# State space stage: a gate half behind every second step of the state scan instead of every fourth

**Profile.** How to read it: one execution, slowest core, us unless ns; L and a number is a source line. 1 busy time by engine, 2 the same in 40 slices (tenths; PEclk the granted TensorE clock), 3 DMA queues, 4 the chain that set the end, 5 groups by cost and what they waited for, 6 DMA issues and landing times.

```text
span 2127.7 us, 38878 instructions
## 1 busy us (share of the span) xinstructions
PE 2035.3 (96%) x15876; PEld 1913.6 (90%) x15876; DVE 1058.9 (50%) x1662; ACT 800.9 (38%) x1138; POOL 133.0 (6%) x206
## 2 busy tenths in 40 slices
PE   7999999898997999999999999999999999999996
PEld 6999888787885566799999999999999999999996
DVE  4444587853562455555644444444444444444443
ACT  5222333242342566654333332323323233233343
POOL 1023000000001122000011000000000000000011
PEclk9999999999997999999999999999999999999998
DMA  7656544455456999646655454554545454554443
GB/s 181 193 152 169 128 119 122 124 144 146 121 198 248 405 374 373 190 148 180 203 148 148 141 155 139 143 168 143 156 129 170 140 155 131 151 167 143 145 131 109
DMA packets 556659, 363.42 MB, mean 171 GB/s; under 512 B 69905, under 2 KB 535266, under 8 KB 555714
## 3 DMA queue, kind: packets, MB, share of 16 engines
q1 hardware_dynamic: 475810, 312.95, 47.8%
q10 hardware_dynamic: 76976, 39.68, 7.0%
q0 software_dynamic: 3760, 9.28, 1.4%
HBM read 344.14 MB, written 22.32 MB: 172 GB/s over the span
## 4 chain that ended last, share of the span: by engine, by line
PE 61%; issue 3%; DVE 1%; ACT 1%; DMA 1%; SPq 1%; POOL 0%; POOLq 0%; DVEq 0%; ACTq 0%
PE bank L278 56%; PE bank L1826 1%; PE bank L1803 1%; PE bank L1862 1%; PE bank L1794 1%; PE bank L1835 1%; DVE w_lo L254 0%; DMA arena<-in_cache_kv_dram 0%; DMA actF<-y_scratch 0%; PE bank L1906 0%; SPq L1272 0%; PE bank L1809 0%; PE bank L1894 0%; SPq L1273 0%; ACT w_hi L249 0%
## 5 line engine op out<-in xcount | busy, mean ns | idle before, releaser
L278 PE MATMUL bank<-hx,w_hi 128*128 128x320 f32 x3072 | 676.3, 309 | 1.5 <-DVE w_lo L254 1.5
L254 DVE TENSOR_TENSOR w_lo<-w_raw,w_hi 128x2048 fp32r<-128x2048 f32 (+2 forms) x222 | 463.9, 2090 | 347.3 <-ACT w_hi L249 347.2
L278 PE MATMUL bank<-act,w_hi 128*128 128x320 f32 x2432 | 537.0, 310 | 3.2 <-DVE w_lo L254 2.4
L278 PEld LDWEIGHTS bank<-hx,w_hi 128*128 128x128 f32 x3072 | 513.7, 188 | 1.9 <-issue 1.8
L249 ACT CAST w_hi<-w_raw 128x2048 fp32r<-128x2048 f32 (+2 forms) x222 | 385.7, 1738 | 319.6 <-PE bank L278 308.3
L278 PE MATMUL bank<-hx,w_lo 128*128 128x320 f32 x1536 | 474.6, 309 | 0.0
L278 PEld LDWEIGHTS bank<-act,w_hi 128*128 128x128 f32 x2432 | 405.9, 188 | 4.7 <-DVE w_lo L254 3.1
L278 PE MATMUL bank<-act,w_lo 128*128 128x320 f32 x1216 | 375.7, 309 | 0.0
L278 PEld LDWEIGHTS bank<-hx,w_lo 128*128 128x128 f32 x1536 | 288.3, 188 | 0.0
L727 PE MATMUL bank<-actr,half_hi 128*128 128x320 f32 x1024 | 236.6, 320 | 17.8 <-DVE half_lo L698 17.6
L278 PEld LDWEIGHTS bank<-act,w_lo 128*128 128x128 f32 x1216 | 228.2, 188 | 0.0
(11 more groups left out here) (388 smaller groups left out, 1758.5 us busy)
## 6 DMA issues: line engine op xcount, KB each, us to landing
arena<-in_cache_kv_dram SPq DMA_DIRECT2D x120, 512.0 KB, 7.0
w_raw<-in_w_gate_dram SPq DMA_DIRECT2D x44, 1024.0 KB, 5.2
w_raw<-in_w_up_dram SPq DMA_DIRECT2D x44, 1024.0 KB, 5.2
w_raw<-in_w_down_dram SPq DMA_DIRECT2D x64, 704.0 KB, 4.6
half_raw<-in_w_in_dram ACTq DMA_DIRECT2D x61, 512.0 KB, 4.2
w_raw<-in_w_in_dram SPq DMA_DIRECT2D x20, 1024.0 KB, 5.1
w_raw<-in_w_glu_dram SPq DMA_DIRECT2D x32, 512.0 KB, 5.0
w_raw<-in_w_out_dram SPq DMA_DIRECT2D x16, 1024.0 KB, 5.7
```

Of the source, the lines that this page charges most:

```text
L254: nc.vector.tensor_tensor(w_lo[s][:, 0:job.kt * job.width], raw[s][:, 0:job.kt * job.width], w_hi[s][:, 0:job.kt * job.width].bitcast(F32) ...
L278: mm = pe.matmul(bank[:, 0:NT], w[s][:, at:at + P], x[:, kk, :], start=first and k == 0 and m == 0, stop=final and k == job.kt - 1 and m == 2)
```

**Timings so far.**

| | before |
|---|---|
| median of three runs | 2129.71 us |
| profiled execution, its own time | 2129.5 us |
| its span | 2127.7 us |
| TensorE busy (matmul) | 2035.3 us, 96% |
| VectorE busy | 1058.9 us, 50% |
| ScalarE busy | 800.9 us, 38% |
| TensorE's share of the chain that ended last | 61% |

**Computes.**

```python
z = _rmsnorm(x, g_mix) @ w_in          # its last 2 * D_MODEL columns: the merge gates mg
...
xr = jnp.einsum('btgc,gpc->btgp', uf, bbr)
xi = jnp.einsum('btgc,gpc->btgp', uf, bbi)
...
_, _, hr, hi = lax.associative_scan(_cplx_affine_combine, (a_r, a_i, xr, xi), axis=1)
...
y = (jnp.einsum('btgp,gcp->btgc', hr, c_re) - jnp.einsum('btgp,gcp->btgc', hi, c_im)
     + d_skip.reshape(SSM_NGROUPS, SSM_GROUP) * uf)
...
m = jax.nn.sigmoid(mg[:, :, 0]) * ya + jax.nn.sigmoid(mg[:, :, 1]) * yb
```

**Modification.** Sixteen halves run during the scan instead of eight, one behind every second step, and the eight output parts are followed by 2, 2, 1, 1, 1, 1, 1, 1 halves instead of 3, 3, 2, 2, 2, 2, 2, 2. `SCAN` is 31, so `SCAN // 2 + 1` is 16. The number of halves in the stage stays 48.

```diff
-        PART_D = (3, 3, 2, 2, 2, 2, 2, 2)
+        PART_D = (2, 2, 1, 1, 1, 1, 1, 1)
...
                 taps(0)
                 taps(1)
-                for _ in range(8):
+                for _ in range(SCAN // 2 + 1):
                     D()
...
                 keep_taps(0)
                 keep_taps(1)
-                for _ in range(8):
+                for _ in range(SCAN // 2 + 1):
                     D()
...
                 for n in range(SCAN):
                     state_step(Ha[:, n], ea[:, n], Ha[:, n + 1])
-                    if n % 4 == 3:
+                    if n % 2:
                         D()
                 D()
```

**Effect.** The kernel needs nearly the same time, 0.37% more.

The changed kernel takes 2140.62 us (median of 20 runs, 2131.91 to 2145.93) against 2131.67 us for the kernel before (20 runs, 2126.59 to 2140.37). The ratio, estimated from all the runs, is 1.0037, 95% interval 1.0027 to 1.0046: slower by 0.37%, or 7.9 us (the two medians alone give 1.0042). The profiled execution took 2137.59 us with a span of 2135.8 us, 8.1 us more than the span before. TensorE's busy time over the whole span hardly moved (2036.6 us against 2035.3 us). That sum does not tell where the loss lies, since a matmul at the lower clock counts as busy for longer; the stretches of this stage do.

What follows compares the result with a forecast made beforehand. TensorE was taken to bound the stage, idling in the scan and full behind it. Scan 20 us later, 15 us given back, so 5 us slower, plus 3 us for the clock: 2138 us, range 2128 to 2145.

Steps and rivals of the forecast that it cites:

- clock term: Taps and outputs behind five new TensorE gaps: about a microsecond's loss each from a lower granted clock, taken as 3 us.
- 5 us from moving the halves: Scan and output parts together: scan ends about 20 us later, parts give back 15 us, so 5 us slower.
- the scan would take the halves at TensorE's pace: State scan: eight more halves of 3.64 us, 29.1 us, fill 9.0 us of idling; scan ends about 20 us later.
- the middle parts would keep their pitch and only gain a gap: Parts going from two halves to one: pitch stays about 10.8 us, TensorE gains a gap of some 3.6 us each.
- parts 1 and 2 give back 11 us and the last part 3.6 us: Output parts behind the scan: first two fall to the 10.8 us pitch, giving about 11 us; last gives 3.6.
- part 7 gives nothing: Next-to-last output part: going from two halves to one, it keeps its pitch of about 10.8 us.
- tables and transfers closing up to TensorE's own work: Rival, output parts: six shrink by up to 3.6 us more, kernel ends near 2113 us; chance of faster 0.07.

**Why the prediction was right in its mechanism, mis-sized in its clock term, and lucky in its sum.**

**The main cause, outright.** Behind the scan TensorE goes through eight output parts; in each it multiplies the part's outputs, then one or more gate halves, then the taps, which need new tables from VectorE. The change took one of two gate halves from the four middle parts (3 to 6), where a half is free. The pitch of these parts is set by a chain that begins with the outputs of a part (copies, ScalarE's rounding, VectorE's split, six table instructions, 7.3 us) and ends with the taps; two halves on TensorE just fill it. With one half TensorE stood still for 3.58 us in each part, the granted clock fell from 1.00 to 0.50 at each of the four gaps, and all or some of the taps and outputs behind it ran at half the clock. The four parts became 6.0 us longer although they held 14 us less work, while the scan had grown by 17.4 us. With the gaps filled by matmuls that nobody reads the ratio to before was 0.9996 (0.9982 to 1.0010) instead of 1.0037; with the four halves put back it was 0.9971 (0.9957 to 0.9985).

The forecast was 2138 us, 8 us more than before: 5 us from moving the halves, 3 us from the clock. Measured were 2140.62 us, by the ratio 7.9 us more than before, slower as forecast.

**That the scan would take the halves at TensorE's pace: right, 2.6 us too dear.** It was put at 20 us later: 29.1 us for eight halves of 3.64 us, less 9.0 us of idling. Measured: 17.4 us. The idling was counted right; from its first half to the outputs of part 1 the scan before had TensorE busy for 30.2 of 39.2 us, and the changed one for 56.8 of 56.9 us. The halves were not: eight more added 26.6 us, since sixteen ran back to back at 3.56 us each (360.08 to 417.00) where eight with waits between them had kept TensorE busy for 3.77 us each. The rest is a start 0.3 us earlier.

**That the middle parts would keep their pitch and only gain a gap: right, and shown.** The gap was forecast at 3.6 us and measured at 3.58 us. With the gaps filled the parts took 10.74 to 10.76 us, the pitch of before. Reordering VectorE alone, tables ahead of the split, shortened them to 8.3 to 9.4 us, so it was this chain, and not the transfers that spread the taps.

**That parts 1 and 2 give back 11 us and the last part 3.6 us: right.** Measured: 11.0 and 3.5 us. The reading behind the 11 us was off: the 44 us from 399 to 443 held parts 1 to 3 nearly whole (43.5 us), not a little over two and a half; three parts at 10.8 us give the 11. That part 7 gives nothing: wrong by 1.2 us. No tables are made in it; what ended it was the spreading transfers for the last part, and the outputs that wait for them began 9.9 us after their taps instead of 11.2 us before. Why this way from taps to outputs was shorter was not tried.

**The clock at 3 us: half of what it cost; this is the term that failed.** The prediction put "about a microsecond's loss" behind each of five gaps and took 3 us in all. Four gaps occurred behind which the clock fell (the fifth was 1.33 us and it stayed at 1.00), and parts 3 to 6 lost 6.0 us: behind the first gap taps and outputs took 5.76 us instead of 3.59 us. The first three gaps make up the 6.0 us; behind the fourth the loss was hidden, since the outputs of part 8 waited for transfers anyway. The trace of the kernel before had the number for it. Behind a gap of 2.21 us earlier in the stage, which ended at 259.35, the clock (third figure from the end) stood at half for about 3 us:

```profile
260.00:261.00 1.00, 1.00 (x6) 1.00 (x5) 1.00 (x3) 0.19 (x1) 0.00 (x0) 0.51 0.85 195
...
263.00:264.00 1.00, 1.00 (x7) 1.00 (x7) 0.00 (x0) 0.00 (x0) 0.00 (x0) 0.78 0.59 178
```

Taps and outputs behind a new gap are 3.6 us of work at full clock, so an estimate from these rows is 1.5 us lost for each gap, 6 to 7.5 us for four or five of them, and not 3 us.

So 5 + 3 = 8 us was forecast, and 7.75 us came in the trace, but as 1.7 + 6.0: two misses of some 3 us each cancelled, and that the sum came so close is luck. What would have made the kernel faster in the forecast, tables and transfers closing up to TensorE's own work, did not happen, since nothing in the change moved the tables. (The 2113 us given for that case counts the last part's 3.6 us twice; with five parts it is near 2117 us.) With the tables moved ahead of the split it did happen, and the kernel took 2125.17 us.

The Trainium skill, page "TensorE: Matmul & The Clock Gate", section "What's actually happening" of its Part 1, says that "the default state is throttled, and activity releases the throttle". This case's trace agrees at the first gap: 0.60 in the third microsecond of standstill, 0.50 behind it, 0.98 and then 1.00 again after some 5.5 us of matmuls.

**What to carry to other kernels.**

Before moving work into an engine's idle time, ask what the work leaves behind: if it sat under a chain that another engine sets, its removal shortens nothing there. Where the trace at hand shows the clock falling behind gaps of that length, price a new gap on TensorE with the work behind it at half the clock, and not at the gap alone; if that work is on the path, filling the gap, even with matmuls that nobody reads, can be worth more than leaving it (here 0.9996 of the time before instead of 1.0037). The remedy that adds no work is the order of the engine that sets the chain: here the tables ahead of the split, the same instructions, gave 0.9962 (0.9948 to 0.9977) of the time before.

**What the runs showed of the hardware that was not expected.**

The length of a gap alone did not tell whether the clock fell. The gap of 2.21 us earlier in the stage, at about 259 us, stands in the traces of all five kernels, 2.21 or 2.22 us long, and all five show a granted clock of 0.50 behind it. Ahead of the last part's outputs there were three gaps of nearly one length, with the gaps filled, with the tables moved ahead, and with the halves put back:

```profile
490.21 0.64 PE L951 MATMUL bank<-mid,ysT 128*40 128x128 f32 x8 [2.75 <-DMA mid<-oT]
482.94 0.64 PE L951 MATMUL bank<-mid,ysT 128*40 128x128 f32 x8 [2.58 <-DMA mid<-oT]
482.31 0.64 PE L951 MATMUL bank<-mid,ysT 128*40 128x128 f32 x8 [2.77 <-DMA mid<-oT]
```

The clock fell behind the first and the third (means of 0.76 over 490 to 497 us and 0.79 over 482 to 490 us) and stayed at 1.00 behind the second. Nor did it always fall within a gap: at the first gap of the changed kernel it was 0.60 while TensorE still stood still, at the fourth it was 1.00 until the taps were done, a microsecond after the gap. What decides it was not tried.

From run to run the time goes with the mean granted clock. Over the 20 runs of the changed kernel the slowest (2145.93 us) had the lowest, 0.973, and the fastest (2131.91 us) the highest, 0.983. The kernel before varies in the same way (29 runs, from 2128.33 us at 0.986 to 2139.79 us at 0.979), so this spread is not the new gaps' alone, and how it divides between them and the rest of the kernel is open.
